# Softmax shares of two attentions: the reciprocal writes the broadcast tile itself, in place of a GpSimd copy

### Which function is being tuned?

```python
def attend(q, k, v, bias, mask, sink):
    s = jnp.einsum('...qhgd,...khd->...hgqk', q, k).astype(jnp.float32) * (HEAD_DIM ** -0.5) + bias
    if mask is not None:
        s = jnp.where(mask, s, NEG_INF)
    if sink is None:
        p = jax.nn.softmax(s, axis=-1)
    else:
        sk = sink.astype(jnp.float32)[..., None, None]
        m = jnp.maximum(jnp.max(s, axis=-1, keepdims=True), sk)
        e = jnp.exp(s - m)
        p = e / (jnp.sum(e, axis=-1, keepdims=True) + jnp.exp(sk - m))
    return jnp.einsum('...hgqk,...khd->...qhgd', p.astype(v.dtype), v)
```

### Which lines change?

VectorE's reciprocal now reads the two row sums as a broadcast operand and writes all 2 x 64 columns of `share`. GpSimd's copy and the semaphore between the two are gone, and so is the column of `stat` that held the reciprocals. `share` has four buffers in place of two, and VectorE waits for the transpose of step n-4 before it writes one again.

```diff
+SHARES = 4
...
-                                ("pt", [P, 2, pt_blocks, P]), ("share", [P, 2, 2, HD]), ("scale", [P, P]),
-                                ("stat", [P, SLOTS, 3, 2])]:
+                                ("pt", [P, 2, pt_blocks, P]), ("share", [P, SHARES, 2, HD]), ("scale", [P, P]),
+                                ("stat", [P, SLOTS, 2, 2])]:
...
-                pe.transpose(PS[:, 7, P:P + rows], mem["share"][0:rows, n % 2, :, :].rearrange("p h d -> p (h d)"),
+                pe.transpose(PS[:, 7, P:P + rows], mem["share"][0:rows, n % SHARES, :, :].rearrange("p h d -> p (h d)"),
...
                 dve.wait_ge(se["exp_done"], 2 * n + 2)
-                if n >= SLOTS:
-                    dve.wait_ge(se["share_ready"], n - SLOTS + 1)
-                dve.reciprocal(st[0:rows, i, 2, :], st[0:rows, i, 1, :]).then_inc(se["inv_ready"], 1)
+                if n >= SHARES:
+                    dve.wait_ge(se["pv_done"], n - SHARES + 1)
+                dve.reciprocal(mem["share"][0:rows, n % SHARES, :, :],
+                               st[0:rows, i, 1, :].unsqueeze(2).broadcast_to([rows, 2, HD])).then_inc(se["share_ready"], 1)
...
-            def share(n):
-                rows = shape_of(cfg, n % BLOCKS)[0]
-                pool.wait_ge(se["inv_ready"], n + 1)
-                if n >= 2:
-                    pool.wait_ge(se["pv_done"], n - 1)
-                pool.tensor_copy(mem["share"][0:rows, n % 2, :, :],
-                                 mem["stat"][0:rows, n % SLOTS, 2, :].unsqueeze(2).broadcast_to([rows, 2, HD]))\
-                    .then_inc(se["share_ready"], 1)
...
-            each_step((share, 0), (norm_squares, 0))
+            each_step((norm_squares, 0))
```

More of the change, by code:

```diff
@@ L308, in trunk @@
         sm = {n: sem(n) for n in names}
-        at_names = "vt_ready sc_done max_ready exp_done inv_ready share_ready pt_done pt_ev pv_done scale_ready o_ev"
+        at_names = "vt_ready sc_done max_ready exp_done share_ready pt_done pt_ev pv_done scale_ready o_ev"
         at_sems = [{n: sem(f"{tag}_{n}") for n in at_names.split()} for tag in "ac"]
```

### What did one profiled run look like?

How to read it: one execution, slowest core, us unless ns; L and a number is a source line. 1 busy time by engine, 2 the same in 40 slices (tenths; PEclk the granted TensorE clock), 3 DMA queues, 4 the chain that set the end, 5 groups by cost and what they waited for, 6 DMA issues and landing times.

```text
span 2895.7 us, 56531 instructions
## 1 busy us (share of the span) xinstructions
PE 2695.4 (93%) x23473; PEld 2548.6 (88%) x23473; DVE 1602.6 (55%) x2968; ACT 953.5 (33%) x1953; POOL 1023.5 (35%) x844
## 2 busy tenths in 40 slices
PE   7997888889889999999999899888989999999996
PEld 6997766665889999999999899766989999999996
DVE  5128677755374544444445799965274444454445
ACT  4003334427343233233224310256153322222323
POOL 2121000001465454445444322220654444444443
PEclk9999999999999999999999999899999999999998
DMA  6595000000201111111111211201111111111111
GB/s 157 60 64 48 4 3 3 3 7 18 99 29 58 46 44 44 59 44 45 59 44 37 101 47 52 94 1 52 62 41 48 44 55 49 44 45 44 52 51 69
DMA packets 51327, 139.48 MB, mean 48 GB/s; under 512 B 7072, under 2 KB 23072, under 8 KB 50848
## 3 DMA queue, kind: packets, MB, share of 16 engines
q1 hardware_dynamic: 51104, 136.31, 19.0%
HBM read 119.71 MB, written 16.59 MB: 47 GB/s over the span
## 4 chain that ended last, share of the span: by engine, by line
PE 84%; DVE 8%; ACT 4%; issue 3%; POOL 1%; DMA 0%; POOLq 0%; DVEq 0%; SPq 0%; ACTq 0%
PE PS L809 11%; PE PS L811 11%; PE PS L810 11%; PE PS L347 7%; PE PS L349 7%; PE PS L348 7%; PE PS L924 6%; PE PS L926 6%; PE PS L925 6%; PE PS L1584 2%; PE PS L2111 2%; PE PS L1693 1%; PE PS L2178 1%; PE PS L2152 1%; PE PS L1705 1%
## 5 line engine op out<-in xcount | busy, mean ns | idle before, releaser
L1136 POOL TENSOR_TENSOR w_lo<-w_raw,w_hi 128x512 fp32r<-128x512 f32 x352 | 434.5, 1242 | 301.3 <-ACT w_hi L982 301.1
L347 PE MATMUL PS<-h_hi,w_hi 128*128 128x384 f32 (+1 forms) x1344 | 444.2, 331 | 41.4 <-DVE h_lo L515 30.0
L809 PE MATMUL PS<-h_hi,w_hi 128*128 128x320 f32 (+1 forms) x1408 | 457.6, 325 | 17.9 <-DVE h_lo L1247 17.0
L810 PE MATMUL PS<-h_lo,w_hi 128*128 128x320 f32 (+1 forms) x1408 | 456.5, 324 | 0.0
L811 PE MATMUL PS<-h_hi,w_lo 128*128 128x320 f32 (+1 forms) x1408 | 456.2, 324 | 0.0
L348 PE MATMUL PS<-h_lo,w_hi 128*128 128x384 f32 (+1 forms) x1344 | 442.8, 329 | 0.0
L349 PE MATMUL PS<-h_hi,w_lo 128*128 128x384 f32 (+1 forms) x1344 | 442.6, 329 | 0.0
L1340 DVE TENSOR_TENSOR x<-PS,x 128x384 f32<-128x384 f32 x528 | 272.5, 533 | 179.9 <-PE PS L926 179.7
L924 PE MATMUL PS<-hid_hi,w_hi 128*128 128x384 f32 (+1 forms) x1056 | 345.7, 327 | 4.0 <-POOL hid_lo L1147 4.0
L926 PE MATMUL PS<-hid_hi,w_lo 128*128 128x384 f32 (+1 forms) x1056 | 344.6, 326 | 0.0
L925 PE MATMUL PS<-hid_lo,w_hi 128*128 128x384 f32 (+1 forms) x1056 | 344.6, 326 | 0.0
(11 more groups left out here) (312 smaller groups left out, 4959.0 us busy)
## 6 DMA issues: line engine op xcount, KB each, us to landing
w_raw<-in_w_gu SPq DMA_DIRECT2D x88, 512.0 KB, 3.6
w_raw<-in_w_d SPq DMA_DIRECT2D x44, 512.0 KB, 4.2
w_raw<-in_w_e SPq DMA_DIRECT2D x20, 512.0 KB, 6.0
w_raw<-in_w_o SPq DMA_DIRECT2D x20, 512.0 KB, 3.6
x<-in_x SPq DMA_DIRECT2D x4, 1536.0 KB, 9.5
x_home<-x SPq DMA_DIRECT2D x1, 4352.0 KB, 13.0
w_raw<-in_w_oe SPq DMA_DIRECT2D x8, 512.0 KB, 6.4
w_raw<-in_w_oo SPq DMA_DIRECT2D x8, 512.0 KB, 3.6
```

What stands on the lines that cost most here:

```text
L347: pe.matmul(out, w_h, a_h, start=k == 0, stop=False)
L809: pe.matmul(out, w_h[:, k, :], hi[:, k, :], start=first and k == 0, stop=False, skip_group_check=True)
L810: pe.matmul(out, w_h[:, k, :], lo[:, k, :], start=False, stop=False, skip_group_check=True)
L1136: pool.tensor_tensor(lo, operand_source(i), hi.bitcast(F32), ALU.subtract).then_inc(sm["operand_lo"], 1)
```

### How fast was the old version?

| | us |
|---|---|
| median of 3 executions | 2896.85 |
| lowest, highest | 2896.83, 2900.3 |
| the profiled execution, its own time | 2898.16 |
| its span in the profile | 2895.7 |
| TensorE busy | 2695.4 (93%) |
| VectorE busy | 1602.6 (55%) |
| ScalarE busy | 953.5 (33%) |
| GpSimd busy | 1023.5 (35%) |

### What was expected?

It took chains through TensorE and ScalarE to bound A, and TensorE to bound C, with VectorE pacing only C's first steps. +2.2 - 0.6 gave about +1.5 us at most, likely +1: 2898 us, range 2894.5 to 2905.

### Faster or slower?

About level: a run takes 0.27% more time than it did.

The changed kernel takes 2905.69 us (median), against 2899.19 us for the kernel before in the same runs. One slow execution of the kernel before, of 4218.92 us, is left out of the comparison; the median of the other seven is 2898.08 us. The ratio is 1.0027 (95% interval 1.0017 to 1.0037), that is about 7.8 us slower. The profiled execution of the changed kernel took 2907.1 us, its span is 2905.0 us.

The account below looks back on a forecast made before the run.

Parts of the forecast that it names:

- the one taken from the copy: VectorE, each step of both attentions: the wide reciprocal streams like a copy and adds 0.12 us, 8.6 us in all.
- the likeliest case: Both attentions: some 18 steps of C pay in full, 2.2 us, less 0.6 gained; at most +1.5 us, likely +1.
- The other side: VectorE's reciprocal at eight times a copy's time per element: 1.0 us more a step, about 2909 us; slower by over 0.2%: 0.17.
- A costs nothing: Attention A: the longer reciprocal goes into VectorE's wait for the scale, about 1 us a step, at no cost.
- GpSimd's copy is worth nothing: Both attentions: removing the copy, 0.29 us in each of 72 steps, gains nothing; TensorE's transpose never sat idle for it.
- The 0.3 us that the end of each attention was to gain: Last step of A and of C: no slack in front of it, so removing the copy gains some 0.3 us twice.

### Why was the prediction wrong?

The main cause of the 7.8 us: a reciprocal on VectorE costs about 6.3 ns for each column that it writes (546 ns for 64 columns, 947 for 128), so the broadcast tile of 128 columns takes 0.94 us where the reciprocal of two took 0.15, and VectorE pays 0.78 us more in each step. In the early steps of attention C, which VectorE paces because convolution taps (multiply-adds over 1118 columns, for the convolution beside the attention) ride in its queue up to step 15, this goes nearly straight into the time. With C's first 18 steps alone put back to the narrow reciprocal and GpSimd's copy, the kernel measured 1.0003 of before (0.9992 to 1.0014), against 1.0027 with the change everywhere; with the change left out and an unread wide reciprocal added on VectorE it measured 1.0027 again.

- The step that failed is the one taken from the copy: "if a reciprocal streams like a copy, each step costs VectorE 0.12 us more". It measured 0.78 us (the next instruction starts 0.86 us after the reciprocal in place of 0.08). The row it rested on had a reciprocal of two elements a partition, in which the cost per element drowns in the fixed cost. The rate was in no row, and the likeliest case was built on the cheap guess all the same.
- The other side was named: several times a copy's time per element, 1.0 us more a step, 2909 us. The chip came out at 0.78 us and 2905.69. The mechanism was right as written there, A swallowing it and C's steps with taps paying; a slowdown of over 0.2% was given 17 chances in 100.
- That rival's size was also off. It let 18 steps pay 0.6 us each, 10.8. In fact these steps paid 7.7 us, or about 6.7 with the clock's part (below) taken off. The six steps with two taps paid 0.70 to 0.72 us, namely 0.78 less the 0.08 us by which the tap's own slot is shorter behind a long reciprocal (2.62 us for two taps in place of 2.70). The steps with one tap paid 0.03 to 0.38, because VectorE still had waits to spend there; steps 11 and 12, right behind the steps with two taps, are the exception (0.71 and 0.38 with the clock at 1.00, more at the lower level). Once the taps had ended, 0.59 us came back in the next step.
- That A costs nothing was right: 0.06 us over 36 steps, while VectorE's wait for the scale there fell from 38.3 to 10.6 us, just about 36 times 0.78.
- That GpSimd's copy is worth nothing was right, for the reason given: its reader never waited for it. Its duration was not 0.29 us in every step, though: that holds in A, while in C the mean was 0.63 us and the longest 1.37, beside VectorE's taps. The 0.3 us that the end of each attention was to gain did not appear (A ends 0.06 us later; with wide reciprocals only in A and from C's step 18 on, C takes 156.55 us from its first reciprocal to its last output product against 156.53 before): in the kernel before, the last step had slack as well. The last copy started at 734.5 us in A and 2006.7 in C and took 0.29 us; the transpose that reads it started at 737.4 and 2014.2.
- Not foreseen: a part of C's time is TensorE's clock. After longer waits for VectorE it was granted 0.50 for a while, and steps 11 to 13 took 9.37 us; with unread products in its waits it stayed at 1.00, in the one execution taken, and they took 8.39. That is 0.98 us. A spell at 0.50 in step 20 cost 1.29 us more, and one that the kernel before had in step 19 fell away and gave 1.64 us back. An estimate from these steps: of the 7.39 us that C pays in this pair of traces, some 0.6 is the clock's and some 6.8 VectorE's.

The Trainium skill ("VectorE: DVE Perf Modes", the walkthrough of the 8-slice pipeline) says that the reciprocal is an iterative divide with a repeat count of 8. The runs fit that in so far as a wide reciprocal takes 0.94 us where a copy of the same shape takes 0.23 to 0.29; that the repeat count is the reason, no run shows.

### What carries over to other kernels?

Take a reciprocal on as few elements as there are, and spread the result with a copy or a broadcast operand: the instruction count falls when the reciprocal does both, but here VectorE's time rose by 0.78 us a step. A duration read from a two-element instruction says next to nothing about its cost per element; when a change makes such an instruction wider, its rate is the term to bound first. And a queue's slack is a matter of steps: the same 0.78 us was as good as free in 54 steps out of 72 and cost nearly its full length in those where other work had filled the queue.

### What did the runs show of the hardware?

- VectorE's reciprocal of f32: 106 to 158 ns for 128x2, 546 for 128x64, 941 to 947 for 128x128, and 933 to 940 for 64x128. The cost goes with the columns written and not with the partitions; a broadcast operand and a plain one take the same time (947 and 944 ns).
- VectorE's copy of 128x128 into the same tile took 228 ns in A and 227 in most steps of C. Four copies in C took 1.86 to 1.93 us: those that started while an elementwise product on GpSimd ran (2.00 us). The wide reciprocal took 0.94 us beside the same product.
- TensorE's granted clock was not settled by a stretch's own instructions. In A, kernels with the same instructions were at 0.50 until 4 us and until 12 us after the first reciprocal. In C it was granted 1.00 through steps 3 to 18 before the change and 0.50 for part of step 19; after the change it was granted 0.50 in step 11, behind longer waits for VectorE, and 1.00 in step 19. In one execution with unread products in these waits it stayed at 1.00 in all of these steps.
